# The weights' high and low halves as four tiles at other SBUF addresses

### Which function is being tuned?

```python
def swiglu_ffn(x, w_gate, w_up, w_down):
    return (jax.nn.silu(x @ w_gate) * (x @ w_up)) @ w_down
...
    x = x + 0.5 * swiglu_ffn(rmsnorm(x, ffn2_norm[l]), ffn2_w_gate[l], ffn2_w_up[l], ffn2_w_down[l])
...
    h = rms_norm(x, norm_pre_g)
    proj = jnp.einsum('bsd,de->bse', h, w_in.astype(h.dtype))
...
    out = jnp.einsum('bsd,de->bse', merged, w_out.astype(merged.dtype))
    return x + rms_norm(out, norm_post_g)
```

### What does the change do?

`w_hi` and `w_lo` become four tiles of 4096 bytes in a partition, one for each half and slot, with alignment of 16 bytes and a gap tile ahead of each. The gaps are 16, 32, 32 and 160 bytes, so the four tiles start at 16, 48, 80 and 240 bytes modulo 512. All that uses them takes the tile of its slot in place of an index into one tile. `scr` and all tiles behind it keep their alignment of 32, and so lie 256 bytes further back. The gap tiles are never read or written.

```diff
-        def sb(name, shape, dt=F32, scope=ctx):
-            return scope.enter_context(nc.sbuf_tensor(name, shape, dt))
+        def sb(name, shape, dt=F32, scope=ctx, align=32):
+            return scope.enter_context(nc.sbuf_tensor(name, shape, dt, align_bytes=align))
...
         w_raw = sb("w_raw", [P, 2, D])
-        w_hi = sb("w_hi", [P, 2, D], F32R)
-        w_lo = sb("w_lo", [P, 2, D], F32R)
+        SLOT_GAPS = {("hi", 0): 16, ("hi", 1): 32, ("lo", 0): 32, ("lo", 1): 160}
+        w_halves = {}
+        for half, slot in SLOT_GAPS:
+            sb(f"gap_{half}{slot}", [P, SLOT_GAPS[half, slot] // 4], align=16)
+            w_halves[half, slot] = sb(f"w_{half}{slot}", [P, D], F32R, align=16)
+        w_hi = [w_halves["hi", slot] for slot in range(2)]
+        w_lo = [w_halves["lo", slot] for slot in range(2)]
...
-                nc.gpsimd.tensor_tensor(w_lo[:, slot, :], w_raw[:, slot, :], w_hi[:, slot, :].bitcast(F32),
+                nc.gpsimd.tensor_tensor(w_lo[slot][:, :], w_raw[:, slot, :], w_hi[slot][:, :].bitcast(F32),
                                         ALU.subtract).then_inc(w_lo_done, 1)
...
-                    whi, wlo = w_hi[:, slot, k * P:(k + 1) * P], w_lo[:, slot, k * P:(k + 1) * P]
+                    whi, wlo = w_hi[slot][:, k * P:(k + 1) * P], w_lo[slot][:, k * P:(k + 1) * P]
...
-                nc.scalar.activation(w_hi[:, slot, :], w_raw[:, slot, :], ACT.Copy).then_inc(w_hi_done, 1)
+                nc.scalar.activation(w_hi[slot][:, :], w_raw[:, slot, :], ACT.Copy).then_inc(w_hi_done, 1)
```

More of the change, by code:

```diff
@@ L523, in high @@
                 def high(u, k):
-                    whi = w_hi[:, u, k * P:(k + 1) * P]
+                    whi = w_hi[u][:, k * P:(k + 1) * P]
                     nc.tensor.matmul(ps[:, 4 + u, :], whi, h_hi[:, k, :], start=(k == 0), stop=False)
@@ L528, in low @@
                 def low(u, k, stop=False):
-                    return nc.tensor.matmul(ps[:, 4 + u, :], w_lo[:, u, k * P:(k + 1) * P], h_hi[:, k, :], start=False,
+                    return nc.tensor.matmul(ps[:, 4 + u, :], w_lo[u][:, k * P:(k + 1) * P], h_hi[:, k, :], start=False,
                                             stop=stop)
@@ L621, in down @@
                         acc = ps[:, half * 4 + dd, :]
-                        nc.tensor.matmul(acc, w_hi[:, slot, at:at + P], mv_hi, start=start and kk == 0, stop=False)
-                        nc.tensor.matmul(acc, w_hi[:, slot, at:at + P], mv_lo, start=False, stop=False)
-                        mm = nc.tensor.matmul(acc, w_lo[:, slot, at:at + P], mv_hi, start=False,
+                        nc.tensor.matmul(acc, w_hi[slot][:, at:at + P], mv_hi, start=start and kk == 0, stop=False)
+                        nc.tensor.matmul(acc, w_hi[slot][:, at:at + P], mv_lo, start=False, stop=False)
+                        mm = nc.tensor.matmul(acc, w_lo[slot][:, at:at + P], mv_hi, start=False,
                                               stop=stop and kk == 1)
@@ L935, in head_values @@
                             tok, acc = slice(tt * P, (tt + 1) * P), ps[:, tt, :]
-                            nc.tensor.matmul(acc, h_hi[:, k, tok], w_hi[:, slot, at], start=(k == 0), stop=False)
-                            nc.tensor.matmul(acc, h_lo[:, k, tok], w_hi[:, slot, at], start=False, stop=False)
-                            mm = nc.tensor.matmul(acc, h_hi[:, k, tok], w_lo[:, slot, at], start=False, stop=(k == DC - 1))
+                            nc.tensor.matmul(acc, h_hi[:, k, tok], w_hi[slot][:, at], start=(k == 0), stop=False)
+                            nc.tensor.matmul(acc, h_lo[:, k, tok], w_hi[slot][:, at], start=False, stop=False)
+                            mm = nc.tensor.matmul(acc, h_hi[:, k, tok], w_lo[slot][:, at], start=False, stop=(k == DC - 1))
                         if half == 0 and k == DC - 2:
@@ L1104, in pooled @@
                                     pe.wait_ge(y_lo_done, DC + src + 1)
-                                whi, wlo = w_hi[:, slot, at:at + P], w_lo[:, slot, at:at + P]
+                                whi, wlo = w_hi[slot][:, at:at + P], w_lo[slot][:, at:at + P]
                                 nc.tensor.matmul(acc, whi, y_hi[:, src, :], start=(ck == 0), stop=False)
@@ L1126, in output @@
                     acc, at = ps[:, 2 * tt + half, :], slice(half * T, (half + 1) * T)
-                    nc.tensor.matmul(acc, m_hi[:, k, tok], w_hi[:, slot, at], start=(k == 0), stop=False)
-                    nc.tensor.matmul(acc, m_lo[:, k, tok], w_hi[:, slot, at], start=False, stop=False)
-                    mm = nc.tensor.matmul(acc, m_hi[:, k, tok], w_lo[:, slot, at], start=False, stop=(k == DC - 1))
+                    nc.tensor.matmul(acc, m_hi[:, k, tok], w_hi[slot][:, at], start=(k == 0), stop=False)
+                    nc.tensor.matmul(acc, m_lo[:, k, tok], w_hi[slot][:, at], start=False, stop=False)
+                    mm = nc.tensor.matmul(acc, m_hi[:, k, tok], w_lo[slot][:, at], start=False, stop=(k == DC - 1))
                     if k == DC - 1 and (half == 1 or tt == TT - 1):
@@ L1635, in first_head @@
                 act.wait_ge(raw_full[u], 16)
-                nc.scalar.activation(w_hi[:, u, :], w_raw[:, u, :], ACT.Copy).then_inc(w_hi_done, 1)
+                nc.scalar.activation(w_hi[u][:, :], w_raw[:, u, :], ACT.Copy).then_inc(w_hi_done, 1)
             for c in range(DC):
```

### Where does the old version spend its time?

How to read it: one execution, slowest core, us unless ns; L and a number is a source line. 1 busy time by engine, 2 the same in 40 slices (tenths; PEclk the granted TensorE clock), 3 DMA queues, 4 the chain that set the end, 5 groups by cost and what they waited for, 6 DMA issues and landing times.

```text
span 1672.3 us, 22225 instructions
## 1 busy us (share of the span) xinstructions
PE 1650.1 (99%) x7820; PEld 1338.8 (80%) x7820; DVE 717.9 (43%) x1149; ACT 645.7 (39%) x1001; POOL 649.3 (39%) x278
## 2 busy tenths in 40 slices
PE   7999999999999999999999999999999999999998
PEld 6888888887887668888888888888888888888886
DVE  4333330205535866333332033577678641553222
ACT  5322331323425763333232133573544522444433
POOL 3444444443332024444444444433322324444444
PEclk9999999999999999999999999999999999999999
DMA  4322222325221002223223233222112112332322
GB/s 168 101 100 91 97 100 88 101 88 176 76 88 64 2 1 88 90 99 100 91 98 101 88 99 103 89 88 76 63 63 75 63 63 91 123 101 88 101 92 97
DMA packets 41955, 149.28 MB, mean 89 GB/s; under 512 B 4784, under 2 KB 4912, under 8 KB 41648
## 3 DMA queue, kind: packets, MB, share of 16 engines
q1 hardware_dynamic: 40112, 142.37, 25.6%
q10 hardware_dynamic: 1792, 6.21, 1.1%
HBM read 145.41 MB, written 2.10 MB: 88 GB/s over the span
## 4 chain that ended last, share of the span: by engine, by line
PE 93%; issue 4%; DVE 1%; POOL 1%; ACT 1%; DVEq 0%; POOLq 0%; ACTq 0%
PE ps L516 21%; PE ps L517 21%; PE ps L518 21%; PE ps L622 5%; PE ps L623 5%; PE ps L624 5%; PE ps L1030 1%; PE ps L1018 1%; PE ps L772 1%; POOL w_lo L471 1%; PE ps L796 1%; PE ps L786 1%; PE ps L936 1%; PE ps L938 1%; PE ps L937 1%
## 5 line engine op out<-in xcount | busy, mean ns | idle before, releaser
L471 POOL TENSOR_TENSOR w_lo<-w_raw,w_hi 128x1024 fp32r<-128x1024 f32 x262 | 634.4, 2422 | 928.1 <-ACT w_hi L1163 921.5
L1163 ACT ACTIVATE w_hi<-w_raw 128x1024 fp32r<-128x1024 f32 x260 | 275.7, 1061 | 891.6 <-PE ps L518 650.5
L516 PE MATMUL ps<-h_hi,w_hi 128*128 128x512 f32 x1040 | 407.8, 392 | 2.3 <-POOL w_lo L471 1.8
L517 PE MATMUL ps<-h_lo,w_hi 128*128 128x512 f32 x1040 | 405.6, 390 | 0.0
L518 PE MATMUL ps<-h_hi,w_lo 128*128 128x512 f32 x1040 | 405.6, 390 | 0.0
L516 PEld LDWEIGHTS ps<-h_hi,w_hi 128*128 128x128 f32 x1040 | 195.7, 188 | 46.4 <-issue 2.8
L518 PEld LDWEIGHTS ps<-h_hi,w_lo 128*128 128x128 f32 x1040 | 195.7, 188 | 41.0
L517 PEld LDWEIGHTS ps<-h_lo,w_hi 128*128 128x128 f32 x1040 | 195.6, 188 | 40.0
L516 PE MATMUL ps<-n_hi,w_hi 128*128 128x512 f32 x512 | 207.0, 404 | 0.0
L517 PE MATMUL ps<-n_lo,w_hi 128*128 128x512 f32 x512 | 202.7, 396 | 0.0
L518 PE MATMUL ps<-n_hi,w_lo 128*128 128x512 f32 x512 | 202.7, 396 | 0.0
(11 more groups left out here) (327 smaller groups left out, 1845.0 us busy)
## 6 DMA issues: line engine op xcount, KB each, us to landing
w_raw<-in_units SPq DMA_DIRECT2D x262, 512.0 KB, 3.3
x<-in_x SPq DMA_DIRECT2D x4, 512.0 KB, 6.7
w<-in_w ACTq DMA_DIRECT2D x1, 2048.0 KB, 7.8
out<-scr SPq DMA_DIRECT2D x8, 256.0 KB, 2.0
scr<-proj ACTq DMA_DIRECT2D x8, 128.0 KB, 3.0
inv_count<-in_inv_count ACTq DMA_DIRECT2D x1, 1024.0 KB, 5.0
const<-in_const SPq DMA_DIRECT2D x1, 772.0 KB, 9.6
cbias<-in_cbias ACTq DMA_DIRECT2D x1, 512.0 KB, 9.9
```

The source lines that it names most:

```text
L471: nc.gpsimd.tensor_tensor(w_lo[:, slot, :], w_raw[:, slot, :], w_hi[:, slot, :].bitcast(F32), ALU.subtract).then_inc(w_lo_done, 1)
L516: nc.tensor.matmul(ps[:, bank, :], whi, hi[:, k, :], start=(n == 0), stop=False)
L517: nc.tensor.matmul(ps[:, bank, :], whi, lo[:, k, :], start=False, stop=False)
L1163: nc.scalar.activation(w_hi[:, slot, :], w_raw[:, slot, :], ACT.Copy).then_inc(w_hi_done, 1)
```

### What were the times without the change?

| | before |
|---|---|
| time, median of 3 | 1675.93 us (1674.03 to 1676.2) |
| span of the profiled execution | 1672.3 us |
| TensorE matmul busy | 1650.1 us (99%), 7820 matmuls |
| TensorE weight load busy | 1338.8 us (80%) |
| VectorE / ScalarE / GpSimd busy | 717.9 / 645.7 / 649.3 us |
| TensorE in the chain that ended last | 93% |

### Faster or slower?

Slower: a run takes 0.94% more time than it did.

The change makes the kernel slower: 1690.7 us (median, 1689.65 to 1691.41) against 1676.07 us (1674.03 to 1676.2), a ratio of 1.0094 with a 95% interval of 1.008 to 1.0108. That is 14.6 us more; each figure is now from four runs.

A forecast was written before the change was run, and what follows sets the result against it. The prediction took TensorE to bound the kernel throughout; 17 us from n and hid plus 2 us from m and o, off 1676 us, gave 1657 us, with a range of 1612 to 1698 us.

The forecast's parts named there:

- TensorE bounds the kernel, so a change in the distance between two matmuls goes straight to the end.: Whole kernel: TensorE is busy for 99% of the span at full granted clock, so start-to-start changes reach the end time.
- The loss depends on where weights and stream lie; n and hid are slower than h because they lie 128 bytes off.: Matmuls of 512 columns: against 213 ns, h loses 13 ns and the down projection 20 ns, seemingly by tile placement.
- The sum: Forecast gain: 2592 matmuls of n and hid times 6.6 ns, 17 us, plus 2 us for m and o.
- The change brings the products of n and hid down to 226.5 ns.: Products of n and hid: likeliest case, 2592 matmuls each come down 6.6 ns to about h's pace, saving 17 us.
- h keeps its 226.5 ns.: h projections: likeliest case, their matmuls stay at about 226.5 ns from start to start after the change.
- The strongest way to the other side: h products: only distance 0 is good, 3120 matmuls go to 233 ns, 21 us more, 1697 us; slower 0.37.
- Part of the 13 ns that h loses against 213 ns may go too.: h products: if say half goes on 3120 matmuls, another 20 us is saved; sets the range's low end.
- Writes at odd multiples of 16 bytes cost nothing.: Splits on ScalarE (1061 ns) and GpSimd (2422 ns): both idle some 900 us ahead, so somewhat slower writes cost nothing.

### Why was the prediction wrong?

Distance means here the start of the weight tile minus the start of the stream tile, modulo 512 bytes; where two are given, they are those of the high and the low half of the weights.

The main cause: the change takes the weights of the h products from a cheap distance (0 bytes, 227 ns from one matmul's start to the next) to two pairs that are dear (16 / 80 in slot 0, 48 / 240 in slot 1; 233.3 and 231.1 ns). On 3120 matmuls these 5.3 ns are 16.4 us, and n and hid give 2.4 us back, which makes 14.0 of the 14.6 us measured. With the four tiles kept and only their distances put back to 0 the kernel took 1675.88 us (ratio to before 1.0005, 0.9995 to 1.0016); with both halves of slot 0 at 80 and both of slot 1 at 48 it took 1691.77 us against 1677.3 for the kernel before beside it, and with 0 / 240 and 16 / 240 in their place 1676.2 (one run each; their h products had 232.1 to 233.3 ns and 227.3 to 228.8 ns from start to start).

Point by point:

- *TensorE bounds the kernel, so a change in the distance between two matmuls goes straight to the end.* Right. TensorE is busy for 99% before and after, waits ahead of the h products are 2.3 and 2.1 us, and the sums of the steps (14.0 us) account for the difference measured (14.6 us).
- *The loss depends on where weights and stream lie; n and hid are slower than h because they lie 128 bytes off.* Right as a reading of the profile before. With 384 idle bytes ahead of hid, n, o and m, which brings them to distance 0, their step fell from 233 to 227 ns and the kernel to 1659.93 us (ratio 0.9906, 0.9887 to 0.9925). The sum gave 17 + 2 us for these products at 226.5 ns; with the idle bytes, where they came to that pace, 14.7 us were won. In the traces hid, n, m and o took 15.7 us less together, n less than the sum had it (7.0 us in place of about 10), and other products took 2.2 us more.
- *The change brings the products of n and hid down to 226.5 ns.* This is the step that failed. It took "away from 128" for "as good as 0". The change moves these pairs to 144 / 208 (slot 0) and 176 / 368 (slot 1), and there they take 233 and 231 ns: 2.4 us are won, where 17 were forecast.
- *h keeps its 226.5 ns.* The second step that failed, and the one that sets the sign. The only reading of h was at distance 0, and none said that 16, 48 or 80 would be as good. The profile had two distances, one cheap and one dear; leaving the cheap one had to be priced at the dear one until shown otherwise. The strongest way to the other side that was named, every distance but 0 as dear as 128, with h at 233 ns and 1697 us, had the sign and the mechanism of the loss. It was too high by what slot 1 kept (231.1 ns) and n and hid won. And not every other distance is dear: with all four tiles at 240 bytes from h the h products took 683.2 ns for three, 227.7 each.
- *Part of the 13 ns that h loses against 213 ns may go too.* Nothing of it did: no unit in any of these kernels ran faster than 226.6 ns from start to start.
- *Writes at odd multiples of 16 bytes cost nothing.* Right: the split on GpSimd went from 2422 to 2434 ns, on ScalarE from 1061 to 1062, and both engines idle some 900 us ahead of them, before and after.

The Trainium skill, page "TensorE: Matmul & The Clock Gate", section "Back-to-back issue gap", gives N / 2.4 + 2.5 ns for an isolated matmul, about 216 ns at 512 columns. The traces here stay above that: about 226.7 ns is the best pace of any unit of these fp32r products, at a granted clock of 1.00, and in the h, n and hid products the addresses add up to 6.7 ns to it.

### What carries over to other kernels?

Where TensorE starts matmuls back to back and loads new weights for each, read the pace from the starts, one group for each pair of tiles; if two pairs of the same shape differ, compute their start addresses before anything else. A pad of a few hundred unused bytes is then a candidate worth 1%, but only to a distance that has been measured, such as 0 here: two distances that differ by 16 bytes can be the best and the worst. Price a move away from a cheap placement at the dear one that the profile shows, not at the cheap one.

### What did the runs show of the hardware?

The time of three fp32r matmuls of 512 columns, each with its own load of 128 x 128 weights, went by distance (weights minus stream, modulo 512 bytes, both halves alike, stream at a multiple of 32) like this: 0: 680 to 681 ns; 16: 680 or 700; 48: 699.9; 80: 696.4; 128: 700.0 (n 698.8); 224: 699.8; 240: 680 to 683; 336: 695.7; 368: 700.0; 384: 700.0 (n 698.9). The other multiples of 16 were not tried in this way.

These values fit a period of 256 bytes as well as one of 512: 80 and 336 agree (696.4 and 695.7), so do 128 and 384, and 240 is then 16 bytes short of 256, so that all cheap distances lie within 16 bytes of a multiple of the period. A distance of 256 was not run, and the period stays open.

Units do not drift between these: a unit settles within a few matmuls into a repeating pattern. At distance 16 (stream h) it repeated 227, 226, 227 ns in most units, and steps of 231 to 236 ns in some. Nearly all of those came right behind other products than those of h, as in the last units of the second layer, where units of h and n alternate. So it seems that what ran before a unit can choose its pace until it ends; no kernel was run to test this alone. This is why a price for each load does not add up: the high half at 16 loaded in 232 to 233 ns beside a low half at 80, and in 227 beside one at 16.

Distance is not all. With every tile moved by 16 bytes, distances kept, the h products took 694.5 ns for three and the kernel 1692.95 us (ratio 1.0105, 1.0087 to 1.0123). Weights at an odd multiple of 16 were fast against a stream at a multiple of 32 (680.2 ns at distance 240), so the stream's own start is the likely part of it; a kernel with only the stream at an odd multiple of 16 was not run, and this stays open. Why the distance matters at all is open too: the traces show the steps, not what the engine does within one. The Trainium skill, page "SBUF — State Buffer", section "Operand start alignment", asks that an operand starts at a multiple of its element size, and says that its rule is about legality and not speed; all placements here keep that rule, and they took between 1659.93 and 1692.95 us.
